# Keys, receptances and key norm of the first couple, groups 1 to 3, made as pairs of units inside rounds -5 to 0

## What was changed

`xunits` hands the K and R pairs of the first couple's groups 1 to 3 to rounds -5 to 0, one pair in a round, and its V pairs of groups 1 to 3 to rounds 1, 3 and 5 in place of 0, 1 and 2. `kkunits` hands the norm of groups 1 to 3 to rounds -4, -2 and 0. The lead keeps group 0 (keys ahead of round -5, norm and receptances ahead of round -4) and gets the V pair of group 0 ahead of round -1. The load of the second couple's receptance weights moves from round -2 to round 0.

```diff
--- before.py
+++ after.py
@@ -675,20 +675,22 @@
 
     def xunits(R):
 
+        early = {-5: ('K', 1), -4: ('R', 1), -3: ('K', 2), -2: ('R', 2), -1: ('K', 3), 0: ('R', 3)}
+        if R in early:
+            kind, g = early[R]
+            return [(kind, 0, g, 0), (kind, 0, g, 1)]
         for c in range(4):
             for kind, first in (('R', 16 * c - 12), ('K', 16 * c - 9), ('V', 16 * c - 1), ('Z', 16 * c + 12)):
                 j = R - first
-                if c == 0 and kind == 'V' and 0 <= j < 4:
-                    return [('V', 0, j, 0), ('V', 0, j, 1)]
-                if 0 <= j < 8 and j % 2 == 0 and (c or kind == 'Z'):
+                if 0 <= j < 8 and j % 2 == 0 and (c or kind in 'VZ'):
                     g = 3 - j // 2 if kind == 'Z' else j // 2
                     return [(kind, c, g, 0), (kind, c, g, 1)]
         return [None, None]
 
     def kkunits(R):
-        for c in range(1, 4):
+        for c in range(4):
             j = R - (16 * c - 6)
-            if 0 <= j < 8 and j % 2 == 0:
+            if 0 <= j < 8 and j % 2 == 0 and (c or j):
                 return [(c, j // 2, 0), (c, j // 2, 1)]
         return [None, None]
 
@@ -761,18 +763,23 @@
         claim(pe, bank, ('dve', 'kt2') + u)
         mm(pe, PS[bank][:], BDm, ktb(u), True, True).then_inc(*pe.tick('kk', *u))
 
-    def pe_lead(pe, g):
-
-        pe_x(pe, ('K', 0, g, 0), CH0, 0)
-        pe_x(pe, ('K', 0, g, 0), CH0, 1)
-        pe_x(pe, ('K', 0, g, 1), CH1, 0)
-        pe_x(pe, ('K', 0, g, 1), CH1, 1)
-        pe_x(pe, ('R', 0, g, 0), GA, 0)
-        pe_x(pe, ('R', 0, g, 0), GA, 1)
-        pe_kk(pe, (0, g, 0), GB)
-        pe_x(pe, ('R', 0, g, 1), CH0, 0)
-        pe_x(pe, ('R', 0, g, 1), CH0, 1)
-        pe_kk(pe, (0, g, 1), CH1)
+    def pe_unit(pe, u, bank):
+        pe_x(pe, u, bank, 0)
+        pe_x(pe, u, bank, 1)
+
+    def pe_lead(pe, R):
+
+        if R == -5:
+            pe_unit(pe, ('K', 0, 0, 0), CH0)
+            pe_unit(pe, ('K', 0, 0, 1), CH1)
+        if R == -4:
+            pe_kk(pe, (0, 0, 0), CH0)
+            pe_kk(pe, (0, 0, 1), CH1)
+            pe_unit(pe, ('R', 0, 0, 0), CH0)
+            pe_unit(pe, ('R', 0, 0, 1), CH1)
+        if R == -1:
+            pe_unit(pe, ('V', 0, 0, 0), CH0)
+            pe_unit(pe, ('V', 0, 0, 1), CH1)
 
     def pe_th(pe, r):
 
@@ -1026,11 +1033,10 @@
             for t4 in range(4):
                 pe_col(pe, 4 * a + t4, W1S[a], t4, ('act' if a == 0 else 'dve', 't1', t4), 't1', a, t4)
         pe.stage('w0')
-        pe_lead(pe, 0)
         for R in range(-5, UNITS + 6):
             if R > 0 and R % 16 == 11:
                 pe.stage(f'w{(R + 5) // 16}')
-            pe_lead(pe, R + 6) if R <= -3 else None
+            pe_lead(pe, R) if R < 0 else None
             pe_round(pe, R)
 
     FTO = (0, 1, 3, 7, 2, 6, 4, 5)
@@ -1136,15 +1142,20 @@
         act.wait_ge('act', 'kr', *u)
         acopy(act, t, t, scale=vcol(V_KK, 2 * u[0] + u[2])).then_inc(*act.tick('krc', *u))
 
-    def act_lead(act, g):
-        act_x(act, ('K', 0, g, 0), CH0)
-        act_x(act, ('K', 0, g, 1), CH1)
-        act_kt1(act, (0, g, 0))
-        act_kt1(act, (0, g, 1))
-        act_x(act, ('R', 0, g, 0), GA)
-        act_norm_kk(act, (0, g, 0))
-        act_x(act, ('R', 0, g, 1), CH0)
-        act_norm_kk(act, (0, g, 1))
+    def act_lead(act, R):
+
+        if R == -5:
+            for p in range(2):
+                act_x(act, ('K', 0, 0, p), [CH0, CH1][p])
+                act_kt1(act, (0, 0, p))
+        if R == -4:
+            for p in range(2):
+                act_norm_kk(act, (0, 0, p))
+            for p in range(2):
+                act_x(act, ('R', 0, 0, p), [CH0, CH1][p])
+        if R == -1:
+            for p in range(2):
+                act_x(act, ('V', 0, 0, p), [CH0, CH1][p])
 
     def o2(r):
 
@@ -1276,11 +1287,10 @@
             act.wait_ge('dma', 'x1', 5)
             act.h.activation(out=T1[:, 0, tsl[t4]], in_=PS[t4][:], func=ACT.Tanh).then_inc(*act.tick('t1', t4))
         act.stage('w0')
-        act_lead(act, 0)
         for R in range(-5, UNITS + 6):
             if R > 0 and R % 16 == 11:
                 act.stage(f'w{(R + 5) // 16}')
-            act_lead(act, R + 6) if R <= -3 else None
+            act_lead(act, R) if R < 0 else None
             act_round(act, R)
 
     def dve_kt2(dve, u, bank):
@@ -1494,13 +1504,13 @@
             dve.wait_ge('dma', 'x1', 5)
             dve.h.tensor_copy(out=T1[:, 1, tsl[t4]], in_=PS[4 + t4][:]).then_inc(*dve.tick('t1', t4))
         dve.stage('w0')
-        for R in range(-6, UNITS + 6):
+        for R in range(-5, UNITS + 6):
             if R > 0 and R % 16 == 11:
                 dve.stage(f'w{(R + 5) // 16}')
-            if R <= -3:
-                dve_kt2(dve, (0, R + 6, 0), GB)
-                dve_kt2(dve, (0, R + 6, 1), CH1)
-            dve_round(dve, R) if R >= -5 else None
+            if R == -4:
+                dve_kt2(dve, (0, 0, 0), CH0)
+                dve_kt2(dve, (0, 0, 1), CH1)
+            dve_round(dve, R)
 
     def pool_kkf(pool, u):
         c, g, p = u
@@ -1622,7 +1632,7 @@
     def pool_slabs(pool, R):
 
         for p in range(2):
-            if R == -2:
+            if R == 0:
                 pool_slab(pool, 'R', 1, p)
             if R in (10, 26, 42, 50):
                 pool_slab(pool, 'Z', 3 if R == 50 else R // 16, p)
@@ -1651,13 +1661,13 @@
         pool.h.memset(EAR[:, :, 0:1], 1.0).then_inc(*pool.tick('en00'))
         pool.h.memset(EBK[:, :, 0:1], 1.0).then_inc(*pool.tick('en0'))
         pool.stage('w0')
-        for R in range(-6, UNITS + 6):
+        for R in range(-5, UNITS + 6):
             if R > 0 and R % 16 == 11:
                 pool.stage(f'w{(R + 5) // 16}')
-            if R <= -3:
-                pool_kkf(pool, (0, R + 6, 0))
-                pool_kkf(pool, (0, R + 6, 1))
-            pool_round(pool, R) if R >= -5 else None
+            if R == -4:
+                pool_kkf(pool, (0, 0, 0))
+                pool_kkf(pool, (0, 0, 1))
+            pool_round(pool, R)
             if R == 61:
                 pool.wait_ge('pe', 'oo', 123)
                 pool_wout(pool, 0)
```

## The program it belongs to

```python
u, gb, gc, zc, r, k, v, zw = jnp.split(h @ w_in, EVEN_SPLITS, axis=-1)
...
rf, kf, vf = r.astype(f32), k.astype(f32), v.astype(f32)
kk = heads(kf * k_k)
kk = kk / jnp.maximum(jnp.sqrt(jnp.sum(kk * kk, axis=-1, keepdims=True)), 1e-12)
k_mod = heads(kf[None] * (1.0 + (iclr - 1.0) * k_a))
...
o, s_fin = _wkv7_scan(_orient(rh, rh), _orient(decay_h[0], decay_h[1]), _orient(k_mod[0], k_mod[1]),
                      _orient(kk, kk), _orient(iclr_h[0], iclr_h[1]), _orient(vh, vh), s0.astype(f32))
```

## Where the time went without the edit

| what | value |
|---|---|
| time, median of 3 runs (lowest to highest) | 2071.14 us (2004.37 to 2097.77) |
| the profiled execution's own time, its span on the slowest core | 1999.59 us, 1998.0 us |
| TensorE busy (share of the span) | 1672.8 us (84%) |
| VectorE, ScalarE, GpSimd busy | 61%, 52%, 46% |
| chain that ended last: TensorE, issue, ScalarE, VectorE | 67%, 10%, 9%, 8% |
| mean granted TensorE clock, cores 0 to 7 | 0.935 to 0.944 |

### Its profile

The page is one execution under the profiler, slowest core; times in us unless marked ns, Lnnn a source line. Parts: engine busy times, 40 slices in busy tenths (PEclk is TensorE's granted clock), DMA queues, the critical chain, the costliest instruction groups (busy, mean ns, idle before and its releaser), DMA issues.

```text
span 1998.0 us, 77016 instructions; the slowest of 8 cores (1982.6 to 1998.0 us)
## 1 busy us (share of the span) xinstructions
PE 1672.8 (84%) x32224; PEld 1047.6 (52%) x32224; DVE 1217.2 (61%) x2152; ACT 1036.9 (52%) x1947; POOL 921.3 (46%) x1096
## 2 busy tenths in 40 slices
PE   0579999987889998899898899988887678999556
PEld 0234444434766666666566666567665333444432
DVE  0566664414556788767788666887766534334665
ACT  0532222054555687666877566876555424355552
POOL 1243333216555676656677656766563332112330
PEclk9989999996999999999999999999988689999678
DMA  9626543700010200100100102000002542101202
GB/s 250 189 58 154 127 95 64 192 8 12 9 17 9 33 9 6 30 11 20 22 7 12 29 9 33 9 6 18 11 30 72 83 115 43 22 32 27 59 22 95
DMA packets 46989, 102.30 MB, mean 51 GB/s; under 512 B 4340, under 2 KB 18036, under 8 KB 44728
## 3 DMA queue, kind: packets, MB, share of 16 engines
q1 hardware_dynamic: 29064, 66.37, 10.6%
q0 software_dynamic: 17584, 31.00, 10.5%
HBM read 107.39 MB, written 20.97 MB: 64 GB/s over the span
## 4 chain that ended last, share of the span: by engine, by line
PE 67%; issue 10%; ACT 9%; DVE 8%; DMA 3%; POOL 2%; SPq 0%; DVEq 0%; ACTq 0%; POOLq 0%
PE ps L305 67%; DMA E<-ada 3%; DVE E L322 3%; POOL E L319 2%; ACT E L309 2%; DVE E L319 1%; ACT G L1135 1%; ACT G L1133 1%; DVE G L322 1%; ACT E L310 1%; ACT E L1950 1%; ACT L1170 0%; DVE HT L313 0%; DVE T L322 0%; DVE OB L322 0%
## 5 line engine op out<-in xcount | busy, mean ns | idle before, releaser
L305 PE MATMUL ps<-E 64*64 64x64 bf16 (+1 forms) x17532 | 509.1, 201 | 79.5 <-issue 34.6
L305 PEld LDWEIGHTS ps<-E 64*64 64x64 bf16 x17532 | 430.0, 112 | 191.8 <-issue 174.0
L309 ACT ACTIVATE E<-ps 128x512 bf16<-128x512 f32 (+2 forms) x680 | 354.5, 562 | 237.1 <-PE ps L305 236.7
L305 PE MATMUL ps<-HT,E 128*128 128x512 bf16 (+1 forms) x1312 | 290.0, 383 | 23.8 <-ACT E L309 13.0
L322 DVE SCALAR_TENSOR_TENSOR E<-E,ps 128x512 bf16<-128x512 bf16 x320 | 216.8, 684 | 143.0 <-PE ps L305 141.6
L305 PE MATMUL ps<-G,E 64*64 64x64 bf16 (+2 forms) x3516 | 221.0, 204 | 20.5 <-issue 13.8
L305 PE MATMUL ps<-HT,G 128*128 128x512 bf16 x832 | 217.1, 394 | 9.1 <-DVE OB L322 6.7
L305 PEld LDWEIGHTS ps<-HT,E 128*128 128x128 bf16 (+1 forms) x1312 | 128.9, 99 | 182.5 <-issue 33.4
L305 PEld LDWEIGHTS ps<-G,E 64*64 64x64 bf16 (+1 forms) x3516 | 168.6, 112 | 42.5 <-issue 34.9
L319 POOL TENSOR_TENSOR T<-T,G 128x512 f32<-128x512 f32 x64 | 74.5, 1163 | 234.4 <-DVE LBS L1388 105.2
L319 DVE TENSOR_TENSOR E<-ps,CB 128x512 bf16<-128x512 f32 x272 | 174.4, 682 | 10.8 <-PE ps L305 10.1
(11 more groups left out here) (191 smaller groups left out, 2899.7 us busy)
## 6 DMA issues: line engine op xcount, KB each, us to landing
E<-ada SPq DMA_DIRECT2D x48, 512.0 KB, 6.3
G<-xT SPq DMA_DIRECT2D x8, 1024.0 KB, 24.0
E<-ewt POOLq DMA_DIRECT2D x32, 256.0 KB, 10.2
x<-G SPq DMA_DIRECT2D x32, 256.0 KB, 3.1
G<-ewt POOLq DMA_DIRECT2D x32, 256.0 KB, 5.6
o_wkv<-E SPq DMA_DIRECT2D x32, 128.0 KB, 1.9
G<-x SPq DMA_DIRECT2D x4, 1024.0 KB, 8.8
E<-owin POOLq DMA_DIRECT2D x2, 2048.0 KB, 16.2
```

The lines of the kernel that those rows point to most:

```text
L305: return pe.h.matmul(out, lhsT, rhs, start=start, stop=stop, **open_)
L309: return act.h.activation(out=out, in_=in_, func=ACT.Copy)
```

## Measured

Change in run time: -0.67%.

The kernel with the change took 0.9933 of the time of the kernel before, 95% interval 0.9914 to 0.9952: 0.67% faster, or about 13 us. In some executions one die's cores ran at a lower clock (three of the six runs of the changed kernel, two of the six of the kernel before, each above 2050 us), and the ratio leaves these out; they alone put the plain medians the other way round.

A forecast was written before the change was run, and what follows sets the result against it. It took a chain TensorE walks in program order (lead group, tanh, cumulative sum, second tanh) as the bound. 16 us gained by round 0 less 3.85 us given back made about 12 us net; it predicted 2057 us, range 1980 to 2085.

The forecast's parts named there:

- forecast sum: Whole kernel: 16 us gained by round 0, less one pair (3.85 us) given back, net about 12 us, 0.6% of the span.
- 16 us gained before round 0: Lead: 23 us removed from the serial front, 19 us put back before round 0, 12 us of it hidden.
- one pair, 3.85 us, given back in the full rounds: Full rounds: one pair now lies there, with the value pairs moved on by a round or more, costing 3.85 us.
- the level from which the gain was taken off: Whole kernel: times before spread from 2004 to 2098 us, the profiled execution at the low end; 2057 us predicted.
- 12 of 19 us of re-added matmuls: Before round 0: five pairs put back beside waits for tanh and cumulative sum, 12 us taken as hidden.
- two slices: From 430 and 450 us: TensorE busy 5.86 and 6.67 of 10 us, some 40% idle, clock 0.66.
- The danger on the other side: Rounds -4, -2 and 0: norm ahead of ScalarE's tanh; at 7 us each, a loss of some 9 us, 2080 us.

## Afterwards

### Why the prediction was right and wrong

The main cause of the measured gain is this. The keys, receptances and norm of groups 1 to 3 stood as blocks ahead of the first rounds; TensorE went idle behind the first two of these blocks, for 4.58 and 5.82 us, until ScalarE had finished the block's norm and then the round's tanh. As pairs inside the rounds they fill waits that are there anyway. Up to the first tanh of round 10, a point with equal work behind it and far from the lead, TensorE's idle time fell from 39.8 to 31.9 us and the kernel stood 12.3 us earlier. Counted from the last instruction ahead of all changed code that every kernel shares, that is 11.8 us. By this count, making groups 1 to 3 as blocks again, each one round later than in the kernel before, with group 0 still split and the values in their old rounds, left nothing (1.4 us later than before); making only group 0 as a block again left 9.2 us.

The size of the forecast sum, about 12 us or 0.6%, agreed with the measured one: 12.3 us at round 10 and a ratio of 0.9933 over the kernel. The forecast also had 16 us gained before round 0 and one pair, 3.85 us, given back in the full rounds. The tanh of round -1, where the changed kernel owes just one pair, came 16.2 us earlier and that of round 10 12.3 us, 3.9 us less. This agreement is partly luck: at the tanh of round 0, with the same one pair owed, the lead was 12.8 us.

The step that failed is the level from which the gain was taken off. The forecast took its gain (12 us by its sum, 14 in its final figure) off 2071.14 us, the median of three runs of which two were high, and gave 2057 us, although it had named the profiled execution, 1999.59 us, as the low end. With three runs more the median of before was 2003.13 us, and the four runs that agree lay between 1995.42 and 2004.37 us; the same 12 us off those gives 1983 to 1992 us, where the three runs of the changed kernel that agree were, 1984.04 to 1986.31 us. As it stood, 2057 us lay 2.7% above the kernel before (2003.13 us) and so pointed the wrong way. The plain median of the changed kernel, 2019.91 us, lay within the range of 1980 to 2085 us, a range so wide that it says little.

The second step that failed is what the gain was made of. The forecast put 12 of 19 us of re-added matmuls down as hidden in idle time, on no more ground than two slices taken as some 40% idle (TensorE was busy 5.86 and 6.67 of 10 us in them, so 41% and 33%), and left the clock out, though it had read a granted clock of 0.66. As the matmuls stay the same in number, those 12 us are a forecast of 12 us less idle time. Idle time fell by 7.9 us only; TensorE's busy time for the same matmuls fell by 4.4 us, as its time at half clock (1.2 GHz) went from 48.5 to 25.9 us. Extra matmuls whose results are thrown away, put into three waits of the kernel before, took the half-clock time to 26.4 us and brought 4.2 us (0.9960 of the whole time, 0.9941 to 0.9980). So of the 11.8 us some 3 to 4 are the clock and 6 to 9 the overlap. Two terms, one too large and one missing, added up to the right sum, and that is luck.

The danger on the other side, that the norm in the middle of rounds -4, -2 and 0 would add 7 us to each, was real but half as large. From one tanh to the next, into those rounds, it took 23.3, 18.7 and 19.3 us against 19.7, 15.2 and 15.9 us before: 3.6, 3.5 and 3.4 us more. In the gap into round -2 the change has a pair of units more, which is worth as much; in the gap into round 0 both kernels issue one pair, so there the 3.4 us are not the pair's. In the gap into round -4 both issue two pairs, with one group's norm before and two groups' norms with the change. That norm can't be had more cheaply by ScalarE's order alone: with only the norm of groups 1 to 3 moved behind the tanh, three waits shrank by 5.9 us together, three new ones of 10.8 us appeared, and the tanh of round 10 came 2.4 us later than before by the same count.

What stays open: the split between the clock and the waits is known to some 2 us, no better, because no run held the granted clock at full speed in both kernels. Within one execution the clock looks dearer: two cores of the kernel before with 42.8 and 55.3 us at half clock needed 268.1 and 276.8 us from the shared instruction to the tanh of round 10, and it isn't shown whether the late core was late through the clock or fell to half clock through being late. Why the kernels tried besides these two reached that shared instruction some 2 us earlier isn't known either. And whether the later value pairs (rounds 1, 3 and 5 in place of 0, 1 and 2) cost or gain anything was not tried by itself.

### What to carry to other kernels

Where a pipeline is filled by blocks ahead of its rounds, look at what the engine in front waits for behind each block; work that can be cut into units is worth more inside the rounds' own waits than in a block, and moving only the waited-for engine's instructions may just move the wait. Count a wait of TensorE twice, once as idle time and once for the half-speed matmuls behind it. And take the level of a forecast from the runs that agree with each other and with the profiled execution, not from a median of three that spread by 93 us. When two executions are compared by a landmark, compare first a point ahead of all changed code: an offset of 2 us there is half as large as what the clock was worth here.

### What the runs showed of the hardware

Useless matmuls made a kernel faster. In the kernel before, TensorE waited 4.58 and 5.82 us in rounds -5 and -4, and the eight f32 matmuls behind each wait took 2.08 us; with 16 and 20 extra 128 x 512 matmuls in these waits, and 8 in the next, they took 1.16 us, and the whole kernel 0.9960 of its time (0.9941 to 0.9980). The Trainium skill, "TensorE: Matmul & The Clock Gate", Part 1, says that "the default state is throttled, and activity releases the throttle"; by that rule filling a wait should pay, and these runs agree, with an estimated price of 0.13 to 0.19 us for each us at half clock in this stretch.

Once low, the clock can stay low while TensorE works on. In the kernel before, a stretch with 17.78 of 24 us busy had a granted clock of 0.51 (windows of core 1):

```profile
464.00:469.00 5.00, 3.48 (x43) 1.78 (x41) 2.90 (x7) 3.83 (x6) 0.41 (x1) 1.00 0.02 3
469.00:493.00 24.00, 17.78 (x224) 11.79 (x224) 12.61 (x18) 9.39 (x16) 19.10 (x21) 0.51 0.03 3
493.00:500.00 7.00, 6.82 (x237) 5.81 (x238) 6.02 (x11) 3.21 (x6) 4.30 (x4) 0.99 0.49 75
```

TensorE had worked without a wait from 453.3 to 467.5 us. It then waited 1.62 us, and the clock fell at about 469 us; the waits of 2.12 and 1.60 us came after the fall, and the rounds' own short matmuls ran on at half speed until about 493 us. The longest such stretch of the changed kernel on this core was about 10 us. The extra matmuls did not remove the stretch: with them it still lasted from about 473 to 490 us on this core.
